# A four-layer decoder trunk on eight cores: VectorE chains cut into single jobs, gates in two steps, table loads written by hand, a reordered first mixer

### What is the reference?

```python
for l in range(DEPTH):
    u = rmsnorm(x, norm1_g[l])
    p = u @ w_in[l]
    xr, gr, bc, cc, hc, ga, gb = jnp.split(p, offs, axis=-1)
    xr, new_rc = causal_dwconv(xr, rconv_st[l], rnn_conv_w[l], rnn_conv_b[l])      # width 4
    hseq, h_last = rglru(xr, h_st[l], gate_a_w[l], gate_a_b[l], gate_x_w[l], gate_x_b[l], lru_lambda[l])
    ya = hseq.astype(dt) * jax.nn.gelu(gr)
    vc, new_sc = causal_dwconv(cc * hc, sconv_st[l], sc_conv_w[l])                 # width 3
    yb = bc * vc
    m = jax.nn.sigmoid(ga) * (ya @ w_branch_a[l]) + jax.nn.sigmoid(gb) * (yb @ w_branch_b[l])
    x = x + m @ w_out[l]
    v = rmsnorm(x, norm2_g[l])
    x = x + (jax.nn.silu(v @ w_ff_gate[l]) * (v @ w_ff_up[l])) @ w_ff_down[l]

# rglru: r and i are sigmoids of block-diagonal products of x (the two gates)
log_a = -LRU_C * r * jax.nn.softplus(-lam)
a = jnp.exp(log_a)
u = jnp.sqrt(jnp.maximum(-jnp.expm1(2.0 * log_a), 1e-12)) * i * x
h_t = a_t * h_{t-1} + u_t
```

### Which lines change?

- The recurrence's chain on VectorE, one job before, becomes four (AT, UU, SC, YA); the three passes of each convolution (CV, C3) become one job each. All are placed by offsets from a table, as are the jobs of ScalarE.
- The step GT, which made both gates of a chunk in four tiles, becomes RG and IG of two tiles each, with CC between.
- ScalarE's table loads are written by hand: a greedy pass picks the table that reaches furthest and loads it right after the last function of the table before.
- The first mixer has its own order: five chunks of the merge gates GA and GB come early, one step a chunk, and are kept in H as float32.
- Where a mixer comes to its first OUT, an FFN step is put ahead of it.
- BC and GR change places in the other mixers, IG comes last in the last chunk, and the additions for the first norm's sum go from GA's times to WA's.

```diff
+def first_steps():
+    early = [(kind, 0, j) for j in range(NEARLY) for kind in ("GA", "GB")]
+    s = []
+    for c in range(NCH):
+        s.append(("XR", 0, c))
+        if c > 0:
+            s.append(("RG", 0, c - 1))
+        s.append(("CC", 0, c))
+        if c > 0:
+            s.append(("IG", 0, c - 1))
+        s.append(("HC", 0, c))
+        s.append(early.pop(0))
+        s += [("GR", 0, c), ("BC", 0, c)]
+    s.append(early.pop(0))
+    s += [("RG", 0, NCH - 1), ("IG", 0, NCH - 1)]
+    s += early
...
 def mix_steps(k):
+    if k == 0:
+        return first_steps()
...
         if c > 0:
-            s.append(("GT", k, c - 1))
-        s += [("CC", k, c), ("HC", k, c), ("BC", k, c), ("GR", k, c)]
+            s.append(("RG", k, c - 1))
+        s.append(("CC", k, c))
+        if c > 0:
+            s.append(("IG", k, c - 1))
+        s += [("HC", k, c), ("GR", k, c)]
+        if c == NCH - 1:
+            s += [("RG", k, c), ("BC", k, c), ("IG", k, c)]
+        else:
+            s.append(("BC", k, c))
...
-        if j < len(b) and (i >= len(a) or db / tb + LAG <= da / ta):
+        fill = i < len(a) and a[i][0] == "OUT" and a[i][2] == 0 and 0 < j < len(b) and out[-1][0] == "WA"
+        if j < len(b) and (i >= len(a) or db / tb + LAG <= da / ta or fill):
...
         if kind == "XR":
-            put(w + 4200, "XB", k, c)
-        elif kind == "GT":
-            put(w + 100, "TV", k, c)
-            put(w + 200, "EX", k, c)
-            put(w + 300, "SQ", k, c)
+            put(w + ACT_AT["XB"], "XB", k, c)
+        elif kind == "RG":
+            for job in ("TV", "EX", "SQ"):
+                put(w + ACT_AT[job], job, k, c)
...
+DVE_AT = dict(HD=-900, CV=(1200, 2700, 3600), HD3=-4000, C3=(600, 1500, 1600), UI=6300, AT=8700, UU=10800, SC=11900,
+              YA=13000, SG=700, SU=100, BC=100, HC=-300, WB=-100, WA=900, OUT=300, DN=-2900, U1=1700, U2=1000)
+ACT_AT = dict(XR=0, CC=0, GR=0, GA=0, GB=0, RG=0, IG=700, SG=0, XB=8000, TV=2000, EX=5100, SQ=6800, Q1=700, Q2=900)
+
+TABLES = ("gelu_apprx_tanh_and_others", "exp_and_others", "natural_log_exp_and_others", "sqrt_and_others")
+HELD_IN = dict(GR=(0,), RG=(0, 1), IG=(0, 1), TV=(0, 1), GA=(0, 1), GB=(0, 1), SG=(0, 1), LAM=(1, 2), EX=(1, 2), LN1=(2,), LN2=(2,),
+               RS1=(1, 2), RS2=(1, 2), RS0=(2,), SQ=(3,))
+
+def act_tables(jobs):
+    need = [(n, HELD_IN[j[0]]) for n, j in enumerate(jobs) if j[0] in HELD_IN]
+    load = {}
+    i = 0
+    while i < len(need):
+        best, reach = 0, i
+        for q in range(len(TABLES)):
+            r = i
+            while r < len(need) and q in need[r][1]:
+                r += 1
+            if r > reach:
+                best, reach = q, r
+        load[need[i - 1][0] + 1 if i else 0] = TABLES[best]
+        i = reach
+    return load
...
-        elif kind == "GT":
-            put(w + 1000, "UI", k, c)
-            put(w + 6500, "UU", k, c)
+        elif kind == "IG":
+            put(w + DVE_AT["UI"], "UI", k, c)
+            late = max(pl.when("RG", k, c), w + DVE_AT["UI"] + 500 - DVE_AT["AT"])
+            for n, job in enumerate(("AT", "UU", "SC", "YA")):
+                at = late + DVE_AT[job]
+                put(min(at, pl.when("WA", k, 0, (0, 0)) - 2000 + 100 * n) if c == NCH - 1 else at, job, k, c)
...
+    def gate_rows(k, j):
+        if k == 0 and j < NEARLY:
+            return [H[:, 4 * j + 2 * q:4 * j + 2 * q + 2, :].rearrange("p a b -> p (a b)").bitcast(F32) for q in range(2)]
+        return s_a[j % 2], s_c[j % 2]
...
-        for job in act_order(pl):
+        jobs = act_order(pl)
+        tables = act_tables(jobs)
+        for nth, job in enumerate(jobs):
             kind = job[0]
+            if nth in tables:
+                e.preload_act_table_set(tables[nth])
...
             elif kind == "UU":
                 x_, r_ = xc[c % 2], ra[c % 2]
-                e.wait_ge(a_ex, i + 1)
-                e.wait_ge(a_sq, i + 1)
-                stt(out=tv[:, 0:W], in0=r_[:, 0:W], scalar=1.0, in1=tv[:, 0:W], op0=ALU.add, op1=ALU.mult).then_inc(v_at, 1)
                 e.wait_ge(v_at, i + 1)
```

More of the change, by code:

```diff
@@ L53 @@
 NSB = 3
+NEARLY = 5
 LAG = 1.12
@@ L60 @@
             WA=(O_MRG + 3072, W_MRG), OUT=(O_OUT, W_OUT), G=(O_FF, W_FF), U=(O_FF + 1024, W_FF), DN=(O_DN, W_DN),
-            GT=(0, 256))
+            RG=(0, 256))
+def first_steps():
[14 more added lines that the diff above has]
+    s += early
+    for kind, j in (("WB", 0), ("WB", 1), ("GA", 5), ("GB", 5), ("WB", 2), ("GA", 6), ("GB", 6), ("WA", 0), ("WB", 3),
+                    ("WA", 1), ("WB", 4), ("WA", 2), ("WB", 5), ("WA", 3), ("WA", 4), ("WA", 5), ("GA", 7), ("GB", 7),
+                    ("WB", 6), ("WB", 7), ("WA", 6), ("WA", 7)):
+        s.append((kind, 0, j))
+    for c in range(NCH):
+        s.append(("OUT", 0, c))
+        if c == 1:
+            s.append(("NS1", 1, 0))
+    return s
 def mix_steps(k):
+    if k == 0:
+        return first_steps()
     s = []
@@ L67, in mix_steps @@
         s.append(("XR", k, c))
-        if c == 0 and k > 0:
+        if c == 0:
             s.append(("NS2", k - 1, 0))
         if c > 0:
-            s.append(("GT", k, c - 1))
-        s += [("CC", k, c), ("HC", k, c), ("BC", k, c), ("GR", k, c)]
+            s.append(("RG", k, c - 1))
[7 more added lines that the diff above has]
+            s.append(("BC", k, c))
     for j in range(NCH):
[L74 to L77, removed]
+        s += [("GA", k, j), ("GB", k, j), ("WB", k, j)]
         if j > 0:
@@ L101, in n_mm @@
 def n_mm(kind):
-    return dict(GT=4, NS1=2, NS2=2, NS0=16, DN=2 * NFF).get(kind, 16)
+    return dict(RG=2, IG=2, NS1=2, NS2=2, NS0=16, DN=2 * NFF).get(kind, 16)
 def stage_order():
@@ L126, in parts @@
 def parts(kind):
-    return [(gi, t) for gi in range(2) for t in range(NT)] if kind == "GT" else [(0, t) for t in range(NT)]
+    return [(0, t) for t in range(NT)]
 class Plan:
@@ L151, in __init__ @@
             if kind in W_AT:
-                cols = {"DN": W_DN, "GT": 256}.get(kind, 1024)
+                cols = {"DN": W_DN, "RG": 256}.get(kind, 1024)
                 for q in range(0, cols, 1024):
@@ L161, in __init__ @@
         for s, q, n in self.loads:
-            r = "gring" if s[0] == "GT" else "ring"
+            r = "gring" if s[0] == "RG" else "ring"
             b = use[r] % size[r]
@@ L168, in __init__ @@
             self.load_order.append((s, q, n, free))
-            held[r, b] = s
+            held[r, b] = ("IG",) + s[1:] if s[0] == "RG" else s
     def done(self, kind, k, c, p=None):
@@ L192, in act_order @@
             at = pl.when(kind, k, c, (gi, t))
-            if kind in ("XR", "CC", "GR", "GA", "GB"):
-                put(at, kind, k, c, t)
-            elif kind == "GT":
-                put(at, "GT", k, c, (gi, t))
+            if kind in ("XR", "CC", "GR", "GA", "GB", "RG", "IG"):
+                put(at + ACT_AT[kind], kind, k, c, t)
             elif kind == "G":
-                put(at, "SG", k, c, t)
+                put(at + ACT_AT["SG"], "SG", k, c, t)
             elif kind == "OUT":
-                put(at + 900, "Q2", k, c, t)
+                put(at + ACT_AT["Q2"], "Q2", k, c, t)
             elif kind == "NS1":
@@ L207, in act_order @@
                 put(w + 20 + t, "RS2", k, c, t)
-            if kind == "GA" and k < NPH and c >= 2:
-                for cc in (range(3) if c == 2 else [c]) :
-                    put(w + 300 + 10 * cc + t, "Q1", k + 1, cc, t)
+            if kind == "WA" and c < NCH - 1:
+                for cc in (range(2) if c == 0 else [c + 1]):
+                    put(w + ACT_AT["Q1"] + 10 * cc + t, "Q1", k + 1, cc, t)
             if kind == "U" and k == NPH - 1 and 2 <= c < 2 + NCH:
@@ L237, in dve_order @@
         if kind == "XR":
-            put(w - 3000, "HD", k, c)
-            put(w + 1200, "CV", k, c)
+            put(w + DVE_AT["HD"], "HD", k, c)
+            for q in range(3):
+                put(w + DVE_AT["CV"][q], "CV", k, c, q)
         elif kind == "CC":
-            put(w - 100, "HD3", k, c)
+            put(w + DVE_AT["HD3"], "HD3", k, c)
         elif kind == "HC":
[L243 to L246, removed]
-            put(w + 1000, "UI", k, c)
-            put(w + 6500, "UU", k, c)
+            for q in range(3):
+                put(w + DVE_AT["C3"][q], "C3", k, c, q)
+        elif kind == "IG":
[4 more added lines that the diff above has]
+                put(min(at, pl.when("WA", k, 0, (0, 0)) - 2000 + 100 * n) if c == NCH - 1 else at, job, k, c)
         elif kind in ("NS1", "NS2"):
@@ L251, in dve_order @@
                 for cc in range(NCH):
[L252 to L261, removed]
+                    put(w + DVE_AT["U" + kind[2]] + 600 * (8 * t + cc), "U" + kind[2], k, cc, t)
+        for t in range(NT):
+            if kind == "G":
+                put(pl.when(kind, k, c, (0, t)) + DVE_AT["SG"], "SG", k, c, t)
+            elif kind in ("HC", "BC", "WB", "WA", "OUT", "DN", "U"):
```

(117 more changed lines are left out.)

8 lines of the change are left out of this document (3 added, 5 removed).

### What did one profiled run look like?

How to read it: one execution, slowest core, us unless ns; L and a number is a source line. 1 busy time by engine, 2 the same in 40 slices (tenths; PEclk the granted TensorE clock), 3 DMA queues, 4 the chain that set the end, 5 groups by cost and what they waited for, 6 DMA issues and landing times.

```text
span 4684.9 us, 88947 instructions; the slowest of 8 cores (4679.5 to 4684.9 us)
## 1 busy us (share of the span) xinstructions
PE 4418.7 (94%) x28484; PEld 2808.6 (60%) x28484; DVE 2511.8 (54%) x4872; ACT 1888.2 (40%) x3370; POOL 1319.6 (28%) x2240
## 2 busy tenths in 40 slices
PE   7988998999999999899899999989989999999997
PEld 4555665665665566566566566656656656655665
DVE  6566356545536536645554653663555455466353
ACT  6455234425524524532542451452353254255121
POOL 1231331232232233133123223313312322322342
PEclk9999998999999999999999999999999999999999
DMA  8766776876776777686777777767767667767787
GB/s 163 94 89 91 106 113 85 113 106 98 104 106 102 98 108 108 87 115 104 99 105 104 103 100 104 109 89 114 111 89 108 106 98 107 107 99 96 111 137 120
DMA packets 287537, 492.28 MB, mean 105 GB/s; under 512 B 36592, under 2 KB 69488, under 8 KB 287088
## 3 DMA queue, kind: packets, MB, share of 16 engines
q0 software_dynamic: 269568, 465.69, 70.3%
q1 hardware_dynamic: 17520, 20.90, 1.8%
HBM read 941.64 MB, written 10.39 MB: 203 GB/s over the span
## 4 chain that ended last, share of the span: by engine, by line
PE 72%; DVE 11%; issue 8%; ACT 8%; DVEq 1%; DMA 0%; ACTq 0%; POOL 0%; SPq 0%; POOLq 0%
PE ps L454 57%; PE ps L506 14%; DVE tv L889 2%; ACT L640 2%; DVE tv L872 1%; PE ps L495 1%; ACT L657 1%; DVE vc L838 1%; DVE ch_sb L826 1%; ACT xcb L591 1%; DVE xc L875 1%; DVE vc L841 1%; ACT ch_sb L604 1%; ACT tv L634 1%; ACT ra L625 1%
## 5 line engine op out<-in xcount | busy, mean ns | idle before, releaser
L454 PE MATMUL ps<-um_sb,ring 128*128 128x354 bf16 (+1 forms) x10752 | 1765.3, 321 | 124.1 <-DVE ch_sb L826 43.5
L974 POOL DMA_DIRECT2D ring<-ws x1776 | 948.5, 535 | 3211.6 <-PE ps L454 2526.2
L454 PEld LDWEIGHTS ps<-um_sb,ring 128*128 128x128 bf16 x10752 | 1064.9, 100 | 751.5 <-issue 156.2
L454 PE MATMUL ps<-uf_sb,ring 128*128 128x354 bf16 (+1 forms) x8448 | 1393.0, 320 | 68.3 <-DVE H L954 42.2
L454 PEld LDWEIGHTS ps<-uf_sb,ring 128*128 128x128 bf16 x8448 | 837.5, 99 | 549.5 <-issue 81.6
L506 PE MATMUL ps<-H,ring 128*128 128x354 bf16 (+1 forms) x4224 | 649.1, 313 | 1.7 <-DVE H L954 1.0
L948 DVE SCALAR_TENSOR_TENSOR sbt<-sbt,ps 128x354 f32<-128x354 f32 (+1 forms) x528 | 262.3, 520 | 665.8 <-ACT sbt L657 664.6
L506 PEld LDWEIGHTS ps<-H,ring 128*128 128x128 bf16 x4224 | 412.8, 98 | 224.2 <-issue 2.7
L657 ACT ACTIVATE sbt<-ps 128x354 f32<-128x354 f32 (+1 forms) x528 | 236.5, 466 | 734.0 <-PE ps L454 440.4
L454 PE MATMUL ps<-R,ring 128*128 128x354 bf16 (+1 forms) x3072 | 490.2, 314 | 3.3 <-DVE R L893 3.3
L921 DVE SCALAR_TENSOR_TENSOR x_sb<-ps,x_sb 128x354 f32<-128x354 f32 (+1 forms) x384 | 197.3, 522 | 410.0 <-PE ps L506 340.7
(11 more groups left out here) (119 smaller groups left out, 3557.1 us busy)
## 6 DMA issues: line engine op xcount, KB each, us to landing
ring<-ws POOLq DMA_DIRECT2D x1680, 256.0 KB, 4.8
ring<-ws POOLq DMA_DIRECT2D x96, 192.0 KB, 4.9
gring<-ws POOLq DMA_DIRECT2D x96, 64.0 KB, 4.6
y<-x_sb SPq DMA_DIRECT2D x8, 708.0 KB, 11.5
y<-x_sb SPq DMA_DIRECT2D x4, 712.0 KB, 14.3
x_sb<-xp SPq DMA_DIRECT2D x2, 1416.0 KB, 22.1
x_sb<-xp SPq DMA_DIRECT2D x2, 1288.0 KB, 42.8
sto<-st_sb SPq DMA_DIRECT2D x4, 408.0 KB, 6.4
```

Of the source, the lines that this page charges most:

```text
L454: ins = e.matmul(out=out[:, 0:n], lhsT=w[:, kk * 128:(kk + 1) * 128], rhs=src(k0 + kk, o, n), start=kk == 0, stop=kk == NCH - 1)
L974: e.dma_start(out=(ring if r == "ring" else gring)[b][:, 0:n], in_=ws_d[s[1] // NG, :, off:off + n], max_dma_last_dim=4096).then_inc(s_w[r ...
```

### What were the times without the change?

| | before |
|---|---|
| time, median of 2 runs | 4683.43 us (4682.92 to 4683.94) |
| the profiled execution's own time | 4686.57 us |
| its span, slowest core | 4684.9 us (cores 4679.5 to 4684.9) |
| mean granted TensorE clock | 0.970 (cores 0.970 to 0.972) |
| PE busy | 4418.7 us, 94%, 28484 matmuls |
| DVE busy | 2511.8 us, 54% |
| ACT busy | 1888.2 us, 40% |
| POOL busy | 1319.6 us, 28% |
| chain that ended last | PE 72%, DVE 11%, issue 8%, ACT 8% |

### What did the forecast say?

The prediction took TensorE to bound the kernel. It summed 165 us from eleven periods and 25 us from the first mixer to 190 us off, 4493 us, and predicted 4495 us, range 4400 to 4625.

### Did it help?

The edit saved 7.1% of the run time.

The changed kernel takes 0.9295 of the time before (95% interval 0.927 to 0.932). The median over 12 runs, 4445.48 us, contains runs in which one die ran at a lower clock, so this document compares runs without such a die: 4347 to 4355 us with a median of 4349, against 4682 to 4687 us with a median of 4684. That is 335 us faster. The forecast of 4495 us (4400 to 4625) had the side right and the time outside its range.

A forecast was written before the change was run, and what follows sets the result against it.

The forecast's parts named there:

- That order and not throughput was lacking: Mixer chunks: TensorE idled 3.45 us of a 15 us stretch though VectorE was busy only 10.8, so the jobs' order was at fault.
- Half of the loss per period comes back: Each of eleven periods regains half of its 31 us, 15 x 11 = 165 us; in-order lists that ignore stalls keep the rest.
- The loss itself: TensorE at 147.8 ns a matmul needs 4210 of 4685 us, so some 475 us are lost, 31 us in the period shown.
- A shorter stall gives back more than its idle time: TensorE: a stall also brings the half clock, so shortening it regains more than the idle time; no separate size given.
- Table load behind the wait: ScalarE in mixer chunks: a 1.28 us table load taken after the wait delays an eviction; the change loads before the wait.
- Smaller bursts of banks by the split gate step: Mixer gate step: the change halves its burst of four banks, easing TensorE's stall; no separate size given.
- Single jobs with evictions between: The jobs of four passes become single ones with evictions between, so evictions wait less; no separate size given.
- First mixer: Nine merge gate steps of about 2.4 us fill about 22 us there, steadier order a few more: 25 us gained.
- the FFN step ahead of the first OUT: Filler where a mixer reaches OUT: covers under a microsecond a period.
- The way to the other side: Late gate copy, exponential and scan delay evictions 1 us in each of 96 chunks: about 4780 us; slower by over 2%: 0.04.

### Why the side was right and the time was not

**The main cause.** The kernel became 335 us faster because the long jobs of ScalarE and VectorE were put at other places in their in-order lists, behind and between the evictions that TensorE needs next. An eviction takes a result out of one of TensorE's eight PSUM banks, and frees it. The pair of runs that shows the cause keeps both gates of a chunk in one burst of four banks and the old step order in the mixers behind the first: with the old places 4684 us, with the new places 4346 us. The cut of VectorE's chains into single jobs goes with the new places; by itself it is worth about 8 us. Before, ScalarE ran the gates, tanh, exponential and square root with their table loads, and the copy for the next gates, ahead of the eviction of the projection CC, which began 7.8 us after the gates' first. The eviction of the FFN's G stood behind CC's, and VectorE sat idle 7.26 us for it. VectorE then ran the recurrence between its evictions of the two tiles of HC, 5.3 us apart, and TensorE came round its eight banks to one not yet free.

**Both engines carry it.** In the changed kernel, ScalarE's jobs put back to their old places, the block of tanh, exponential and square root ahead of CC, cost some 144 us (4492 us), with 91.0 us of waits for CC's eviction. With VectorE's old places put back as well it took 4765 to 4769 us, another 274 us, with waits of 79.9 us for H, the FFN's product, and 74.4 us for HC's. In the kernel with one burst and old places, moving the block and the recurrence by one step, behind CC, brought 164 of 338 us (4520 us); what was left were waits of 98.1 us for H behind 7.6 us of convolution and recurrence in one run on VectorE. VectorE's old places alone, with ScalarE's block behind CC at its new place, were not run, so how the two shares add is open.

**That order and not throughput was lacking: right.** The prediction read this from a stretch in which TensorE idled though VectorE was busy only 10.8 of 15 us. VectorE and ScalarE do no less work than before (2526.2 and 1910.4 us busy against 2511.8 and 1888.2), and a period, the stretch after which one mixer and one FFN repeat, holds the same matmuls in 357 us where it took 383.

**Half of the loss per period comes back: the step that failed.** The prediction took 15 of a supposed 31 us in each of eleven periods, 165 us, since a plan that ignores stalls would leave the rest. The whole loss came back, 26 us a period: from 353 to 3566 us, nine periods, the changed kernel's TensorE has no idle time. In the first 353 us of the profiled runs the changed kernel gets about 40 us ahead; 299 us were gained after that, of which eleven periods of 26 us are 286. Once no eviction is late TensorE keeps the plan's pace, 150.1 ns a matmul measured against 150 planned, so the plan's times are the real ones. No row of before showed a reason for a remainder; half was a hedge, not a reading. It put the time outside the range: with 26 us in place of 15 the prediction's sum gives 4683 - 286 - 25 = 4372 us, below its lower end of 4400, while the 15 us that it was short in the first mixer would have left it inside.

**The loss itself was read too large.** The prediction took 147.8 ns a matmul from a 15 us stretch that lists 101 or 102 of them. A stretch also lists the matmuls that cross its edges, so that was too short. The 357 us period without idle time has 2378, 150.1 ns each; 28484 of them need 4275 us and not 4210, and a period of before lost 383 - 2380 x 0.1501 = 26 us, not 31.

**A shorter stall gives back more than its idle time: right.** Of 339.4 us between the two spans, 125.5 us are busy time of the same matmuls, as the granted clock rose from 0.970 to 0.997. The page "TensorE: Matmul & The Clock Gate" of the Trainium skill (Part 1) has two levels, full rate and half, set by how busy the engine has been; the stretches of before with idle time, at 0.89 granted, agree with that.

**Table load behind the wait: read as part of the stall, but worth nothing.** The prediction named a load of 1.28 us as taken after a wait. In that row, at 1531.44 us, ScalarE had not waited: the eviction of CC ended 0.02 us before the load began, so the load was part of the block and there was no wait to hide it in. With automatic loads in the changed kernel it took 4345 to 4347 us, no slower than with loads by hand, and the number of loads is the same (317 before, 318 after).

**Smaller bursts of banks by the split gate step: wrong as a gain.** With both gates in one burst again, BC ahead of GR, and the new places kept, the kernel took 4344 to 4348 us. Nor does the split protect from badly placed jobs: with the old offsets the split kernel took 4371 us where they counted from the second gate, and 4765 us where they counted from the first.

**Single jobs with evictions between: a small part.** With the chains whole at the place of their first job the kernel took 4354 to 4358 us, so the cut brought about 8 us, hardly more than the spread of the changed kernel's runs (4347 to 4355). The Trainium skill ("Perfetto Trace Analysis", Optimizing Scalar/DVE Operations) says that where Scalar or Vector aren't saturated but cause bubbles elsewhere, breaking up instructions may let work finish sooner. The runs agree in sign; the place in the list was worth some forty times as much.

**First mixer: sized 25 us, about 40.** In the first 353 us the changed kernel ran 2058 matmuls against 1789 on the slowest cores, 269 x 0.15 = 40 us; core by core it is 38 to 49 us. But this stretch also has the new places. With old places and the new first mixer the first 200 us held 1145 against 922 matmuls, 33 us ahead, and the total was still 4684 us: its later periods were about 2.5 us longer each. What lengthened them was not isolated. The first mixer's order alone was not run, and neither was the FFN step ahead of the first OUT, which the prediction priced at under 1 us a period.

**The way to the other side did not come.** The prediction feared that the late copy, exponential and scan would hold up the next chunk's evictions by 1 us in each of 96 chunks. In the changed kernel TensorE is busy in all of the stretch from 353 to 3566 us, nine periods, so none does.

### What carries over to other kernels?

Where every engine works through a fixed list, ask first which long job stands ahead of a late eviction in its list, and try moving it by a step. Here it paid to put long passes behind the evictions whose banks TensorE took next, and to keep two long runs of one engine apart. An offset means nothing without the step that it counts from; after steps are reordered, print the lists and compare the neighbours. And when one cause explains all of the loss in a steady period, take off a part of the gain only for a reason that a row shows.

### What did the runs show of the hardware?

- Idle time did not always cost the same clock. With ScalarE's block ahead of CC, TensorE waited 69 times for CC's eviction, 1.3 us on average, yet the granted clock was 0.993 to 0.994 on its cores; of the 145.0 us between its span (4490.5 us) and the changed kernel's, 117.7 us were idle time and 27.3 us busy time. Before, with 40 waits for H of 2.0 us on average and single waits of up to 4.9 us, it was 0.970, and 125.5 of 339.4 us were busy time. Which feature of the waits makes the difference was not isolated.
- A table load took 1283 ns in all 318 cases of the changed kernel, and what followed it began at once: tanh ended at 1105.40 us, and CC's eviction began at 1106.71 us, 1.31 us later. The Trainium skill ("ScalarE: Activation LUTs", What ACT_TABLE_LOAD costs) gives the same 1283 ns and a drain of 1380 ns on top; the drain does not show here, and the measurement decides.
- All eight cores kept TensorE busy 99% of the time at a mean granted clock of 0.997.
- Once the first mixer ran faster, TensorE caught up with its weight loads: on the slowest core 9.3 us in six waits for weights (0.7 us in two before), with the DMA engines' share at 1.02 to 1.06 from 30 to 90 us.
